# Attention units issued in pairs, with the four rope products of two units next to each other

**Profiler page.** How to read it: one execution, slowest core, us unless ns; L and a number is a source line. 1 busy time by engine, 2 the same in 40 slices (tenths; PEclk the granted TensorE clock), 3 DMA queues, 4 the chain that set the end, 5 groups by cost and what they waited for, 6 DMA issues and landing times.

```text
span 709.0 us, 9760 instructions; the slowest of 8 cores (699.5 to 709.0 us)
## 1 busy us (share of the span) xinstructions
PE 601.1 (85%) x2748; PEld 237.4 (33%) x2748; DVE 388.4 (55%) x471; ACT 368.4 (52%) x585; POOL 285.0 (40%) x243
## 2 busy tenths in 40 slices
PE   2898858999979989978988677989889797989674
PEld 0134324445425445433332222333233232323221
DVE  1005264163365355156576566777777777887614
ACT  3104654575475475434655254576665757576422
POOL 4000252513544633463467981535344433525210
PEclk9997988979999999989999898999999999999868
DMA  8999730030130110007942331010110202020212
GB/s 227 322 273 308 232 111 31 1 120 1 16 119 2 16 60 2 0 1 126 261 109 70 120 118 60 26 64 31 63 58 31 89 31 89 31 90 18 86 47 119
DMA packets 19907, 63.37 MB, mean 89 GB/s; under 512 B 4496, under 2 KB 5520, under 8 KB 17808
## 3 DMA queue, kind: packets, MB, share of 16 engines
q1 hardware_dynamic: 14832, 56.32, 23.0%
q0 software_dynamic: 5024, 6.42, 6.2%
HBM read 58.29 MB, written 10.88 MB: 98 GB/s over the span
## 4 chain that ended last, share of the span: by engine, by line
PE 63%; ACT 10%; DMA 9%; POOL 6%; issue 6%; DVE 3%; SPq 1%; POOLq 0%; ACTq 0%; DVEq 0%
PE p_O L619 10%; PE p_M L671 9%; PE p_A L594 8%; PE p_A L397 8%; PE p_A L598 6%; PE p_O L397 4%; DMA s_aout<-w_ada 3%; DMA s_g_v_bc<-g_v 3%; PE p_A L406 3%; PE p_M L643 3%; ACT s_PT L839 2%; DMA s_xin<-xs 2%; ACT s_xn L711 2%; PE p_O L406 2%; POOL s_yres L1302 2%
## 5 line engine op out<-in xcount | busy, mean ns | idle before, releaser
L839 ACT ACTIVATE s_PT<-p_A 128x1024 bf16<-128x1024 f32 x160 | 162.4, 1023 | 111.2 <-PE p_A L598 107.9
L1112 DVE TENSOR_TENSOR s_accD<-s_accD,s_PT 128x1024 f32<-128x1024 f32 x104 | 172.0, 1654 | 37.6 <-ACT s_PT L839 34.6
L1278 POOL TENSOR_TENSOR s_accP<-s_accP,s_PT 128x1024 f32<-128x1024 f32 x40 | 101.7, 2542 | 86.9 <-ACT s_PT L839 86.0
L619 PE MATMUL p_O<-s_PT,s_ckv_tok 128*128 128x512 bf16 x320 | 98.5, 390 | 39.7 <-ACT s_PT L839 25.1
L594 PE MATMUL p_A<-s_QpT,s_ckvT 128*128 128x512 bf16 x320 | 98.0, 389 | 0.1
L1196 POOL TENSOR_TENSOR s_sga<-s_vt 128x512 f32<-128x512 f32 x20 | 20.8, 1039 | 96.1 <-ACT s_vt L747 96.1
L619 PEld LDWEIGHTS p_O<-s_PT,s_ckv_tok 128*128 128x128 bf16 x320 | 25.2, 98 | 82.6 <-issue 66.6
L598 PE MATMUL p_A<-s_QrR,s_KrT 64*128 64x512 bf16 x256 | 51.0, 395 | 0.0
L594 PEld LDWEIGHTS p_A<-s_QpT,s_ckvT 128*128 128x128 bf16 x320 | 31.6, 100 | 40.5 <-issue 5.2
L1156 DVE TENSOR_TENSOR s_yres<-p_M,s_xres 128x512 f32<-128x512 f32 x32 | 22.0, 691 | 40.7 <-PE p_M L671 34.6
L891 DVE TENSOR_SCALAR s_xn<-s_xin,s_rst 128x1024 bf16<-128x1024 f32 x20 | 14.7, 778 | 53.1 <-ACT s_rst L690 53.1
(11 more groups left out here) (235 smaller groups left out, 954.8 us busy)
## 6 DMA issues: line engine op xcount, KB each, us to landing
s_xin<-xs SPq DMA_DIRECT2D x16, 512.0 KB, 4.4
s_xres<-xs SPq DMA_DIRECT2D x16, 512.0 KB, 3.4
ys<-s_yres SPq DMA_DIRECT2D x16, 512.0 KB, 2.7
s_wo_st<-w_o SPq DMA_DIRECT2D x8, 512.0 KB, 3.4
s_xin<-xp SPq DMA_DIRECT2D x4, 512.0 KB, 9.2
s_QpT<-w_ada SPq DMA_DIRECT2D x2, 1024.0 KB, 13.2
s_aout<-w_ada SPq DMA_DIRECT2D x2, 1024.0 KB, 21.4
s_sgb<-w_ada SPq DMA_DIRECT2D x2, 1024.0 KB, 27.2
```

Source lines behind the costliest of these rows:

```text
L619: ins = pe.matmul(psO[:, hh * 512:(hh + 1) * 512], lhsT=ckv_tok[:, c * 128:(c + 1) * 128], rhs=PT[U % 4][:, hh * 512:(hh + 1) * 512], star ...
L839: act.activation(out=PT[U % 4][:, :], in_=psA[U % 2][:, :], func=AF.Exp).then_inc(a_exp, 1)
L1112: dve.tensor_tensor(out=ad[:, :], in0=ad[:, :], in1=PT[U % 4][:, :], op=ALU.add).then_inc(v_acc, 1)
L1278: pool.tensor_tensor(out=accP[:, :], in0=accP[:, :], in1=PT[U % 4][:, :], op=ALU.add).then_inc(p_acc, 1)
```

**Starting point.**

| what | value |
|---|---|
| median of 3 runs (lowest to highest) | 712.03 us (709.03 to 714.91) |
| the profiled execution's own time | 710.56 us |
| its span, slowest core (all cores 699.5 to 709.0) | 709.0 us |
| PE busy / PE weight load busy | 601.1 us (85%) / 237.4 us (33%) |
| DVE busy | 388.4 us (55%) |
| ACT busy | 368.4 us (52%) |
| POOL busy | 285.0 us (40%) |
| exponentials L839, 160 of them | 162.4 us, 1023 ns each |
| PE share of the chain that ended last | 63% |

**Task.**

```python
# one layer, DEPTH = 1; 8 sequences of 2048 latent tokens, 512 cached context keys each
h = rmsnorm(x, norm_g) * (1 + scale) + shift
u, v, g_a, c_q, c_kv, k_rope, g_b = split(h @ w_in)
a_out = chunk_mlp(u, v, w_s, b_s, g_v) * silu(g_a)
q = (rmsnorm(c_q) @ w_uq).reshape(B, L, 4, 128 + 64)          # nope part, rope part
ckv = rmsnorm(c_kv)                                           # 128 latents per key
kn, vv = expand(ckv, w_ukv)                                   # keys and values of 4 heads
logits = einsum('bqhn,bkhn->bhqk', q_nope, kn) + einsum('bqhr,bkr->bhqk', q_rope, k_rope)
p = softmax(logits * ATTN_SCALE)                              # over 2048 own + 512 cached keys
attn = einsum('bhqk,bkhv->bqhv', p, vv)                       # own keys rotated, cached unrotated
y = concat(a_out, attn * silu(g_b)) @ w_o
x = x + gate * y;  y_out = rmsnorm(x, final_g)
```

**Modification.** TensorE now issues the scores of two units in one go: latent products of U, rope products of U, rope products of U+1, latent products of U+1. The accumulation of U+1 is therefore opened by its rope products and closed by its latent products. Then come the side work of U and U+1 and the PV products of both. The wait for the exponential of U-2 (and U-1) stands ahead of each unit's products as before. ScalarE, VectorE and GpSimd read the same list in the new order: their sequence of units and side steps is the old one, but for the copy of the first half of psO on ScalarE (oca), which now stands after the second unit of a block and no longer after the first. The numbers and shapes of all products are unchanged.

```diff
--- before.py
+++ after.py
@@ -92,14 +92,16 @@
 def make_plan_b():
     plan = []
     side = side_plan()
-    for U in range(160):
-        plan.append(("S", U + 1))
-        plan += side.get(U, [])
-        if U % 20 == 19:
-            plan.append(("ocv", U // 20))
-        plan.append(("unit", U))
+    for U in range(0, 160, 2):
+        plan.append(("S", U + 2))
+        for V in (U, U + 1):
+            plan += side.get(V, [])
+            if V % 20 == 19:
+                plan.append(("ocv", V // 20))
+            plan.append(("unit", V))
         if U % 20 == 0 and U > 0:
             plan.append(("oca", U // 20 - 1))
+        plan.append(("PV", U))
     plan += [("oca", 7)]
     for U in range(160, 180):
         plan += side.get(U, [])
@@ -568,8 +570,8 @@
                               stop=True).then_inc(F_full, 1)
 
 
-            def scores(U):
-                b, pair, c = U // 40, (U // 20) % 2, U % 20
+            def scores_begin(U):
+                b = U // 40
                 if U == 0:
                     for h in range(4):
                         pe.wait_ge(*tdone(("ctk", h + 1)))
@@ -582,22 +584,37 @@
                         pe.wait_ge(F_done[i], max(v // 6 + 1 for v in TB.F.values() if v % 6 == i))
                 else:
                     pe.wait_ge(a_exp, U - 1)
-                if c == 0 and pair == 0 and b > 0:
+                if U % 40 == 0 and b > 0:
                     for h in range(4):
                         pe.wait_ge(*fdone(("q", b + 1, h)))
                     pe.wait_ge(p_qr, 2 * b + 2)
-                k0 = c * 128
+
+            def latent(U, first):
+                b, pair, k0 = U // 40, (U // 20) % 2, (U % 20) * 128
                 ps = psA[U % 2]
+                for hh in range(2):
+                    q0 = b * 2048 + (2 * pair + hh) * 512
+                    ins = pe.matmul(ps[:, hh * 512:(hh + 1) * 512], lhsT=ckvT[:, k0:k0 + 128],
+                                    rhs=QpT[:, q0:q0 + 512], start=first, stop=not first)
+                return ins
+
+            def rotary(U, first):
+                b, pair, c = U // 40, (U // 20) % 2, U % 20
+                ps, k0, r0 = psA[U % 2], c * 128, b * 1024 + pair * 512
                 Qr = QrR if c < 16 else QrU
                 for hh in range(2):
-                    q0 = b * 2048 + (2 * pair + hh) * 512
-                    pe.matmul(ps[:, hh * 512:(hh + 1) * 512], lhsT=ckvT[:, k0:k0 + 128], rhs=QpT[:, q0:q0 + 512],
-                              start=True, stop=False)
-                r0 = b * 1024 + pair * 512
-                for hh in range(2):
                     ins = pe.matmul(ps[:, hh * 512:(hh + 1) * 512], lhsT=KrT[hh * 64:hh * 64 + 64, k0:k0 + 128],
-                                    rhs=Qr[hh * 64:hh * 64 + 64, r0:r0 + 512], start=False, stop=True)
-                ins.then_inc(S_full, 1)
+                                    rhs=Qr[hh * 64:hh * 64 + 64, r0:r0 + 512], start=first, stop=not first)
+                return ins
+
+            def scores(U):
+
+                scores_begin(U)
+                latent(U, True)
+                rotary(U, False).then_inc(S_full, 1)
+                scores_begin(U + 1)
+                rotary(U + 1, True)
+                latent(U + 1, False).then_inc(S_full, 1)
 
             scores(0)
             for step in PLAN_B:
@@ -605,20 +622,21 @@
                 if kind == "S":
                     if step[1] < 160:
                         scores(step[1])
-                elif kind == "unit":
-                    U = step[1]
-                    c = U % 20
-                    pe.wait_ge(a_exp, U + 1)
-                    if U == 0:
-                        for i in (4, 5):
-                            pe.wait_ge(F_done[i], max(v // 6 + 1 for v in TB.F.values() if v % 6 == i))
-                    elif c == 0:
-                        pe.wait_ge(a_oc, U // 20)
-                        pe.wait_ge(v_oc, U // 20)
-                    for hh in range(2):
-                        ins = pe.matmul(psO[:, hh * 512:(hh + 1) * 512], lhsT=ckv_tok[:, c * 128:(c + 1) * 128],
-                                        rhs=PT[U % 4][:, hh * 512:(hh + 1) * 512], start=(c == 0), stop=(c == 19))
-                    ins.then_inc(e_pv, 1)
+                elif kind == "PV":
+                    for U in (step[1], step[1] + 1):
+                        c = U % 20
+                        pe.wait_ge(a_exp, U + 1)
+                        if U == 0:
+                            for i in (4, 5):
+                                pe.wait_ge(F_done[i], max(v // 6 + 1 for v in TB.F.values() if v % 6 == i))
+                        elif c == 0:
+                            pe.wait_ge(a_oc, U // 20)
+                            pe.wait_ge(v_oc, U // 20)
+                        for hh in range(2):
+                            ins = pe.matmul(psO[:, hh * 512:(hh + 1) * 512], lhsT=ckv_tok[:, c * 128:(c + 1) * 128],
+                                            rhs=PT[U % 4][:, hh * 512:(hh + 1) * 512], start=(c == 0),
+                                            stop=(c == 19))
+                        ins.then_inc(e_pv, 1)
                 elif kind == "gate":
                     i = step[1]
                     j, n, k = i // 4, (i // 2) % 2, i % 2
```

**Forecast.** It took TensorE as the attention stage's limit (busy 45.79 of 50 us). Gains of 7 and 5 us, less 6 us of longer waits partly paid by about 4, sum to 10 us: 702 us from 712, range 694 to 714.

**Effect.** Slower: a run takes 2.6% more time than it did.

The changed kernel took 729.49 us in the median, and the ratio to the kernel before is 1.0257 with a 95% interval of 1.0222 to 1.0292. It is slower by 2.6%. One of the four executions, 771.52 us, fell in the chip's slower state, in which a die is granted a lower clock; the ratio compares the others. The profiled execution spans 728.1 us on its slowest core (719.3 to 728.1 over the cores), where before it was 709.0.

What follows compares the result with a forecast made beforehand.

Steps and rivals of the forecast that it cites:

- where side products are issued, about 35 pairs, TensorE sets the pace: Attention-stage pairs with side products: TensorE is the limit there, so the saved rope switches gain 7 us.
- move to the scores: TensorE's waits for exponentials at PV products, 25.1 us before the change, would come ahead of the scores instead.
- 0.21 us in each of 80 pairs, 17 us at most: Scores of two units: four rope products in a row need 1.49 us, not 1.70; not all of it arrives.
- 7 + 5 = 12: Gains: 7 us in about 35 pairs with side products, 5 us in the other 45, at 0.1 to 0.15 each.
- the strongest way to the other side: All 80 pairs: each loses some 0.35 us on exponentials against 0.21 gained, waits cost clock; about 724 us; slower: chance 0.12.
- The wait behind the logarithm and reciprocal: Eight times, ScalarE's 2.1 us step between two exponentials makes TensorE wait perhaps 0.8 us longer, 6 us in all.
- the later copy at the block borders: ScalarE at block borders: the copy no longer delays the following exponential, about 4 us, partly paying for longer waits.

**Why the prediction was wrong.**

It forecast 702 us from 712, by a count of what TensorE saves, and the kernel took 729.49 (ratio 1.0257).

**The main cause: the output projection of the prompt, ten units of 160, took 63.9 us in place of 40.4.** The change moves TensorE's side products behind the scores of two units, and the second of these waits for one exponential later than the old order did. There ScalarE has the square of each of the prompt's four row blocks in its list just ahead of an exponential (31, 34, 37 and 40). That exponential waits for the square, and the square for GpSimd's sum of the row block. The scores behind it on TensorE wait for the exponential, and now the output products of the next row block stand behind those scores. VectorE and then GpSimd wait for the products, and the next square for GpSimd, so that the products of a row block start only when the square of the one before is done: from one square to the next it took 18.8, 16.6 and 15.2 us in place of 11.1, 9.8 and 10.8. TensorE idles 8.48, 8.53, 8.10 and 5.51 us there, where it idled 5.43, 1.95, 2.31 and 4.23, and it works at half clock for some us afterwards. Three runs show it. With the pairs kept and only those side products put ahead of the scores, the ten units took 41.8 us and the kernel 713.97 us (1.0038). With pairs in those units alone and the old order elsewhere, it took 63.4 us and the kernel 731.88 us (1.0297). With the squares two units later and TensorE's order untouched, the stretch took 39.5 us and the kernel 714.28 us (1.0020).

**The step that failed** was "where side products are issued, about 35 pairs, TensorE sets the pace", which let the pairs there gain 7 us. It was read from the stretch from 500 to 550 us. In the prompt's stretch GpSimd set the pace before the change: it was busy 44.12 of the 50 us from 380 to 430 and held 67% of the chain of work that sets the time from 383 to 425 us. The side work there is of another kind too, with a sum on GpSimd and a square two units behind the products. The waits of the kernel before pointed at it: ScalarE's squares waited 20.3 us for GpSimd's `s_yres` in only four waits, and TensorE's longest wait for an exponential, 5.4 us, was there. The prediction did name that wait's total, 25.1 us, and let it "move to the scores"; it did not ask what stands behind it in TensorE's order.

**What the rope products save was sized rightly and placed wrongly.** The scores of two units take 1.50 us, as forecast, and 1.71 with the order inside the pair put back. This is the cost of going in and out of half-height products, about 0.1 us each way. The Trainium skill says the same (TensorEngine Tiling, Key Properties: "Changing tiling mode (not just tile) drains the TensorE"), and the trace agrees with the 1.50 against 1.71 us. But 0.21 us in each of 80 pairs, 17 us at most, came to 3.9 us of time, measured with the slow stretch mended and the clock kept (705.45 us with four rope products in a row, 709.3 with the order inside the pair put back). The forecast was 7 + 5 = 12. Part of it is never saved: where ScalarE's logarithm and reciprocal delay the second exponential, TensorE waits between the two rope pairs, as here in the kernel after:

```profile
495.73 0.39 PE L606 MATMUL p_A<-s_QrR,s_KrT 64*128 64x512 bf16 x2
497.88 0.39 PE L606 MATMUL p_A<-s_QrR,s_KrT 64*128 64x512 bf16 x2 [1.76 <-ACT s_PT L857]
```

Another part is met by VectorE. With side products behind two exponentials, VectorE's own work on them and then its running sums come later, and the exponential four units on waits for these. The waits of ScalarE between 455 and 655 us, before the change and then after it:

```profile
ACT s_PT L839 <- PE p_A L598: 66.7, 78, 2.1
ACT s_PT L839 <- DVE s_accD L1108: 1.4, 3, 0.5
```

```profile
ACT s_PT L857 <- DVE s_accD L1130: 30.9, 19, 2.6
ACT s_PT L857 <- PE p_A L606: 25.2, 19, 2.3
```

Waits for VectorE's sum went from 1.4 to 30.9 us. Both parts grow with the rope order: with the slow stretch mended and the clock kept, ScalarE waited 33.0 us in the same 200 us for these sums with four rope products in a row and 25.7 with the order put back, and TensorE 13.4 and 8.9 us for exponentials. How the missing 13 us divide between the two was not measured.

**The clock was priced at nothing in the forecast, and named only in its unfavourable case.** Between exponentials 40 and 159 the pairs saved time wherever the clock stayed full (38.1 us for units 60 to 80 and 38.0 for 120 to 140, against 39.2 and 38.9), and lost it where it fell (40.3 for 80 to 100, with 5.1 us at half clock, against 39.2 with none). In all, 30.7 us at half clock in place of 3.4. The granted clock fell to 1.2 GHz after TensorE had idled 1.73 to 2.01 us in the pairs behind a long ScalarE step, as here:

```profile
527.82 0.48 PE L606 MATMUL p_A<-s_QrR,s_KrT 64*128 64x512 bf16 x2 [2.01 <-ACT s_PT L857]
528.23 1.04 PE L597 MATMUL p_A<-s_QpT,s_ckvT 128*128 128x512 bf16 x2
529.06 1.91 PE L636 MATMUL p_O<-s_PT,s_ckv_tok 128*128 128x512 bf16 x4
```

Before the change idle times of 1.51 to 1.74 us at the same places (units 60 to 159; 1.84 us once on two of the cores) were followed by none. With those idle times filled by repeated products, down to about 0.9 us, time at half clock fell from 22.2 to 3.4 us and the time from 713.97 to 705.45 us, ratios 1.0038 and 0.9946. The Trainium skill describes such a case (TensorE: Matmul & The Clock Gate, A second HAM failure mode: psum-queue depth-cycling), where short idle times between groups of matmuls cost throughput through a clock that falls and rises; the runs here agree. Why 1.76 us is followed by a fall in one block and not in another is left open. So the strongest way to the other side that the prediction named, pairs that lose 0.35 us each on the exponentials and also lose clock, was right about the clock alone, and that its 724 us lie nearer to the measured time is luck: the ring in the prompt's output projection was not in it. At full clock 20 units took 39.2 us before, 38.5 in pairs with the order inside the pair put back, and 38.0 with four rope products in a row: handing over in pairs gained 0.7 us by itself and the rope order 0.5.

**The other terms.** The wait behind the logarithm and reciprocal was forecast to grow by 0.8 us in each block, 6 us in all; it grew from 1.63 to 1.76, about 1 us in all. What the later copy at the block borders gave, forecast as 4 us, was not measured by itself. From the start of the last exponential to the end the kernel lost 3.0 us, which was not forecast. Of these, 1.7 lie ahead of TensorE's last sums over the exponentials, which start 8.4 us after it in place of 6.8: VectorE begins its last three running sums 1.4 us behind the start of that exponential, in place of 0.2 us ahead of it, since they stand in its list behind output products that TensorE now issues later. The start of the stage gained 3.8 us up to exponential 29, and 3.0 with the rope order put back, so most of it belongs to the pairs and not to the rope products; why was not tried.

**What to carry to other kernels.**

Before work is regrouped on one engine, list for each stretch what each group now stands behind, and follow that wait around all engines: if the next wait of the same kind needs, by any path, work that was just moved behind this one, the stretch becomes serial, whatever the averages say. Price a saving only in the stretches where that engine is the limit, and look at each kind of side work by itself: the pairs of a dozen units of 160 took back more than all the others could have given. When TensorE's idle time is gathered into fewer, longer pieces, look at the granted clock of the stretch as well as at the busy time.

**What was not expected of the hardware.**

Adding products made the kernel faster: in the kernel with the prompt's side products ahead of the scores, 12 times 0.86 us of repeated matmuls, placed in idle time, brought the mean granted clock between 455 and 655 us from 0.95 to 1.00 and the time from 1.0038 to 0.9946 of before. Idle times of 1.76 us were followed by 3.4 us at half clock in some blocks, and by none in others, while 1.84 us in the kernel before, on two cores, was followed by none; the runs give no threshold.
